# Moving five conditioning sums of the first layer from the feed-forward part's first products to its second products

## What was changed

In layer 0 the calls of `ada_now` after tiles 4 to 8 of the first products go; the one after the last tile stays. In the second products of layer 0 `ada_step` now acts on three of four pieces, where it acted on every second one. Layer 1 stays as it was.

```diff
@@ in ffn, behind tile(u, None), u = 0 to 8 @@
                 h = act.did(C.activation(phh[:, :, :], pf[:, :, :], ACT.Copy))
                 V.wait_ge(*h)
                 p_ready = dve.did(V.tensor_tensor(pll[:, :, :], pf[:, :, :], phh[:, :, :], ALU.subtract))
-                ada_now()
-            else:
+            if u >= 4 and layer == 1:
                 ada_now()
@@ in ffn, ahead of the second products @@
         gated_in = lambda k: pe.wait((s_gate, 5 * max(k + 1, KF - 2)))
-        ada["of"] = (3, 4) if layer else (1, 2)
+        ada["of"] = (3, 4)
         y = project((hh, hl), KF, sums[0:2], need=gated_in)
```

## The program it belongs to

```python
D_MODEL, SEQ, DEPTH, D_FF = 1024, 256, 2, 2816

def swiglu(x, w1, w3, w2):
    return (jax.nn.silu(x @ w1) * (x @ w3)) @ w2

def first_block(x, p, ...):
    for i in range(DEPTH):
        mix = mixer_mla_sb(x, ...) if i % 2 == 0 else mixer_fox(x, ...)
        x = layer_norm(DEEPNORM_ALPHA * x + mix, ln1_g[i], ln1_b[i])
        x = layer_norm(DEEPNORM_ALPHA * x + swiglu(x, ffn_w1[i], ffn_w3[i], ffn_w2[i]), ln2_g[i], ln2_b[i])
        x = x + jax.nn.sigmoid(x @ ple_w_gate[i] + ple_b_gate[i]) * (p[i] @ ple_w_proj[i])
    return x

def second_block(x, c, w_ada, b_ada, ...):
    mod = jax.nn.silu(c) @ w_ada[l] + b_ada[l]
    sh1, sc1, ga1, sh2, sc2, ga2 = jnp.split(mod, 6, axis=-1)
    ...
```

## Baseline

| | |
|---|---|
| median of three runs | 1722.66 us (1719.67 to 1726.52) |
| the profiled execution's own time | 1721.52 us |
| span of the profile | 1720.2 us |
| TensorE matmul busy (PE) | 1691.2 us, 98% |
| TensorE weight load busy (PEld) | 1496.3 us, 87% |
| VectorE busy (DVE) | 1283.2 us, 75% |
| ScalarE busy (ACT) | 969.9 us, 56% |
| GpSimd busy (POOL) | 234.6 us, 14% |
| granted TensorE clock | 0.997 of full speed |
| HBM, mean over the span | 184 GB/s |

### Profiler output for the unedited kernel

One profiled execution on the slowest core, in us unless ns is written; L12 is line 12 of the kernel. 1 busy time (PEld: TensorE's weight loads), 2 busy tenths in 40 slices (PEclk: granted clock), 3 DMA queues, 4 the chain that ended last, 5 costly groups with the idle time before them and its releaser, 6 DMA issues.

```text
span 1720.2 us, 30150 instructions
## 1 busy us (share of the span) xinstructions
PE 1691.2 (98%) x10170; PEld 1496.3 (87%) x10170; DVE 1283.2 (75%) x2549; ACT 969.9 (56%) x1798; POOL 234.6 (14%) x172
## 2 busy tenths in 40 slices
PE   9999999999999999989999999999999999999998
PEld 8888888799988888889899999999988888888886
DVE  5468877867788788867658766889987676666667
ACT  5746554466555544557454548988874544333333
POOL 2120000012100000322117883000000000000000
PEclk9999999999999999999999999999999999999999
DMA  7535767655547677544235555444445565555554
GB/s 246 182 131 155 259 213 273 219 169 212 198 151 270 208 278 259 161 152 146 86 129 178 173 182 169 139 147 145 139 146 189 189 195 184 195 195 191 191 193 146
DMA packets 86579, 317.50 MB, mean 185 GB/s; under 512 B 9664, under 2 KB 9936, under 8 KB 85968
## 3 DMA queue, kind: packets, MB, share of 16 engines
q1 hardware_dynamic: 77328, 279.48, 49.4%
q10 hardware_dynamic: 7200, 25.45, 4.0%
q0 software_dynamic: 1952, 11.25, 1.9%
HBM read 315.08 MB, written 1.05 MB: 184 GB/s over the span
## 4 chain that ended last, share of the span: by engine, by line
PE 66%; DVE 7%; ACT 2%; DMA 2%; issue 1%; POOL 0%; DVEq 0%; SPq 0%; ACTq 0%
PE bank L273 13%; PE bank L277 13%; PE bank L274 13%; PE bank L2337 10%; PE bank L2341 5%; PE bank L2575 3%; DVE wl L199 3%; PE bank L1250 2%; ACT wh L192 1%; DMA ring<-in_stream 1%; PE bank L1254 1%; DMA ada<-in_w_ada 1%; PE bank L622 1%; DVE ada L384 1%; PE bank L676 1%
## 5 line engine op out<-in xcount | busy, mean ns | idle before, releaser
L192 ACT ACTIVATE wh<-ring 128x1024 fp32r<-128x1024 f32 x526 | 555.6, 1058 | 537.8 <-PE bank L277 356.7
L199 DVE TENSOR_TENSOR wl<-ring,wh 128x1024 fp32r<-128x1024 f32 x468 | 572.8, 1226 | 281.7 <-ACT wh L192 280.4
L273 PE MATMUL bank<-wh,xs 128*128 128x512 f32 (+1 forms) x780 | 279.6, 358 | 2.1 <-DVE wl L199 0.8
L277 PE MATMUL bank<-wh,xs 128*128 128x512 f32 (+1 forms) x780 | 275.7, 353 | 0.0
L274 PE MATMUL bank<-wl,xs 128*128 128x512 f32 (+1 forms) x780 | 275.4, 353 | 0.0
L2337 PE MATMUL bank<-xs,wh 128*128 128x512 f32 x736 | 250.8, 402 | 0.0
L1250 PE MATMUL bank<-xs,wh 128*128 128x512 f32 x672 | 212.7, 396 | 3.1 <-DVE wl L199 3.1
L273 PE MATMUL bank<-xs,wh 128*128 128x256 f32 x616 | 177.4, 288 | 0.3 <-ACT fox_v L1127 0.2
L277 PE MATMUL bank<-xs,wl 128*128 128x256 f32 x616 | 174.3, 283 | 0.0
L199 POOL TENSOR_TENSOR wl<-ring,wh 128x1024 fp32r<-128x1024 f32 x57 | 138.5, 2432 | 262.1 <-ACT wh L192 168.6
L274 PE MATMUL bank<-xs,wh 128*128 128x256 f32 x616 | 174.2, 283 | 0.0
(11 more groups left out here) (505 smaller groups left out, 2845.7 us busy)
## 6 DMA issues: line engine op xcount, KB each, us to landing
ring<-in_stream SPq DMA_DIRECT2D x529, 512.0 KB, 3.4
ada<-in_w_ada ACTq DMA_DIRECT2D x48, 512.0 KB, 4.5
rows<-in_rows POOLq DMA_DIRECT2D x1, 2560.0 KB, 11.3
rows<-in_rows POOLq DMA_DIRECT2D x3, 512.0 KB, 5.9
con<-in_early POOLq DMA_DIRECT2D x1, 1374.0 KB, 14.4
x_feature_major<-in_x_fm SPq DMA_DIRECT2D x4, 256.0 KB, 6.2
x<-in_x_tm POOLq DMA_DIRECT2D x1, 1024.0 KB, 5.8
rows<-in_rows POOLq DMA_DIRECT2D x1, 1024.0 KB, 7.8
```

The source lines that it names most:

```text
L192: C.activation(wh[q % AHEAD][:, :], ring[slot][:, :], ACT.Copy).then_inc(s_high, 1)
L199: low.tensor_tensor(wl[q % AHEAD][:, :], ring[slot][:, :], wh[q % AHEAD][:, :], ALU.subtract).then_inc(s_low, 1)
L273: T.matmul(o, left[0], right[0], start=start, stop=False, skip_group_check=True)
L277: return T.matmul(o, left[1], right[0], start=False, stop=stop, skip_group_check=True)
```

## Measured

New time over old: 1.0031, so close to no change.

The changed kernel took 1727.88 us (median of 11 runs, 1723.84 to 1733.70) against 1722.09 us for the kernel before (median of 11 runs beside it). The ratio is 1.0031, with a 95% interval from 1.0019 to 1.0042: 0.3% slower. A second set of 12 runs, taken later with the experiments, gave 1725.54 us and a ratio of 1.0015, from 1.0004 to 1.0026. The loss is real, and it varies from run to run. The profiled execution took 1723.87 us and is one of the quickest of its eleven, so its trace shows less than the usual loss.

A forecast was written before the change was run, and what follows sets the result against it. The prediction took TensorE to bound the kernel where the change acts. It summed 1722.66 - 0.75 (idle time regained in the first products) + 0.8 (waits in the second products) = 1722.7 us, between 1718.5 and 1727.0 us.

The forecast's parts named there:

- 0.75 us was taken as the most: Layer 0's first products, 170 to 190 us: TensorE can get back at most the 0.75 us it idles there.
- the three pieces that are split ahead: Second products: three stream pieces are split ahead, so most waits for conditioning tiles and stream pieces are hidden from TensorE.
- the price of 0.8 us: Layer 0's second products: fifteen sums should cost plus 0.8 us, as in layer 1 with three sums to four pieces.
- the row of 0.8 us: Layer 1's second products: of VectorE's 6.5 us and ScalarE's 30.0 us of waits, only 0.8 us reached TensorE's matmuls.
- nothing behind them shifts in order: Behind layer 0's second products: order unchanged, because both layers' totals stay at sixteen and twenty-one sums.
- The strongest way to a slower end: Layer 0 has less slack: each of fifteen sums passes a 0.93 us wait to TensorE, giving 1736.6 us; slower by over 0.5%: 0.05.
- the 0.5% that was held most likely: Whole kernel: a time within 0.5% of the kernel before, given a chance of 0.92.

## Looking back

### Why the prediction was wrong

**The main cause.** Layer 0's last conditioning sums now stand, on VectorE and in order, right ahead of the normalization, on which TensorE's next transposes depend, and their tiles come late. VectorE waits for a tile (2.23 us in one trace, 2.09 us in another), sums it, and only then begins the normalization. TensorE idles ahead of the transposes 1.42 us in the first trace of the changed kernel and 4.38 us in another; in the kernel before it went from the last product to the transposes without idling. With no calls behind the last pieces, the kernel took 1722.54 us, a ratio of 1.0006 (0.9995 to 1.0017). The change as made took 1727.88 us and 1.0031 (1.0019 to 1.0042) in a first set of runs, 1725.54 us and 1.0015 (1.0004 to 1.0026) in a second. The second interval overlaps that of the kernel without those calls; over all 24 runs of the changed kernel the mean is 1726.64 us, against 1723.29 us for the eleven runs without them.

**Both halves are needed.** With five of the fifteen transfers left out and all sums kept, the ratio was 1.0001 (0.9992 to 1.0011). With all transfers kept and the sums cut to 64 of 1024 columns, it was 0.9998 (0.9987 to 1.0008). So it is neither bandwidth alone nor VectorE's load alone. A late tile costs when a long instruction has to follow it on the engine that the next stage waits for.

**Why the tiles are late is argued and not shown.** The transfers are busier: from 264 to 325 us the DMA share rose from 0.79 to 0.90, with 0.99 in the busiest ten microseconds, and the median time from the issue of layer 0's conditioning tiles to their landing rose from 4.54 to 5.31 us. But there is a rival. The tiles have two buffers, so a transfer can go out only when the sum two tiles earlier is over. In the first trace of the changed kernel 11 of the 14 transfers that depend on such a sum went out within 0.06 us of its end; in the kernel before none went out sooner than 0.42 us after it. The two tiles that VectorE waited longest for ahead of the normalization differ: that of the 2.23 us went out 1.34 us after its sum and took 6.95 us to land, that of the 2.09 us, in the other trace, went out at once (0.03 us) and took 5.57 us. Leaving out transfers and shortening the sums loosen this chain too. A third buffer was not tried, so how the lateness divides stays open.

**What was right.** That TensorE's idle time in the first products comes back: 0.75 us was taken as the most, and the first products went from 120.15 to 118.87 us, 1.28 us. The direction held, the bound did not. In all traces without those sums they last 118.86 to 118.89 us. That most waits for transfers are hidden by the three pieces that are split ahead was right for the middle of the second products: with the calls behind the last pieces alone taken out they are 60.34 us against 59.68 us. In the traces of the changed kernel single waits in the middle came through all the same (0.58 us at 304 us in one, 1.49 us at 306 us in another).

**The step that failed: the price of 0.8 us, read from layer 1.** The prediction priced fifteen sums beside the second products by layer 1, which has three sums to four pieces already, and took the idle time in front of TensorE's matmuls in the list of waits there. The same trace had a larger number. Layer 1's second products, at three sums to four pieces, lasted 61.15 us, and layer 0's, at one sum to two pieces, 59.68 us: 1.47 us for the same 22 pieces. In two places of layer 1 a matmul began 0.93 and 0.63 us after the one before it, where 0.23 us is usual, while the one before still counted as busy for a part of that time; that part is not in the row of 0.8 us, and the number of matmuls in ten microseconds (43 against 45) had shown it. In the three traces of the changed kernel layer 0's second products came to 61.11 to 61.83 us, 1.74 us more than before on average.

**What the sum left out: the end of the stage.** The prediction asked whether a wait comes through to the matmuls of the second products, and not what VectorE has to do next; that nothing behind them shifts in order was right, and it said nothing of when the normalization begins. The stretch from the second products to the transposes was put at no change, and this is the larger of the two misses. It was 3.54 us in layer 0 before and became 5.05, 7.92 and 3.95 us in three traces, 2.10 us more on average. So the sum was forecast as 0.75 us gained and 0.8 us lost; in the three traces it was 1.28 us gained, 1.74 us lost in the second products and 2.10 us lost behind them, 2.56 us in all. The baseline is one trace. In one more execution of the same code, with small matmuls added only behind it, the second products lasted 59.68 us and the normalization began 0.73 us earlier than before, counted from the start of the first products, so the loss does not come every time.

**The clock.** The strongest way to a slower end was seen in TensorE taking over every wait, at 1736.6 us, and not in the granted clock. In one run of the changed kernel TensorE idled 4.38 us ahead of the transposes, and the granted clock then was 1.2 GHz for 6.83 us, within which the transposes took 3.68 us instead of 2.20. In the other two traces, with idle times of 1.42 and 0.41 us there, it did not fall in layer 0. The Trainium skill, TensorE: Matmul & The Clock Gate, section "What's actually happening", says that "the default state is throttled, and activity releases the throttle"; the trace agrees, with its clock at 0.50 to 0.52 of full speed after the standstill and at 1.00 again behind 337 us. Over all 24 runs of the changed kernel the mean clock is 0.9951, over 75 runs of the kernel before, made beside the experiments, 0.9960. As an estimate, the clock's share missing, times the run's time, is 8.42 us against 6.96 us, so about 1.5 us of the 3.9 us between the two means (1726.64 and 1722.71 us) lie in the clock and 2.5 us in the delay itself, near the 2.56 us of the three traces. Most of this rests on the first eleven runs (0.9945); the second set, with 0.9956 against 0.9960 beside it, gives about 0.7 us. Filling the pause with twelve small matmuls gave a ratio of 1.0020 (1.0008 to 1.0033), but these matmuls themselves put off the transposes by about 2 us, so that run does not price the clock; the size of the clock's part is an estimate and not shown.

**What stays open.** One call more in the tail of the kernel before, whose transfers are less busy, gave 1.0013 (0.9998 to 1.0028), and one call less in the changed kernel 1.0013 (1.0001 to 1.0026). How the loss divides among the last three calls was not settled, nor what a third buffer for the tiles would give.

The time fell 0.9 us outside the range, and within the 0.5% that was held most likely; the second set's 1725.54 us would have lain inside the range.

### What to carry to other kernels

Side work on an engine that runs in order should end some pieces before the stage's last, because what comes next on that engine may be the one thing that all others wait for; a wait that is hidden in the middle of a stage is not hidden at its end. When a trace already has the planned density in another place, compare the length of the whole stage there, up to the first instruction of the next one, and not the waits in one row: layer 1 up to its transposes took 65.51 us against 63.22 us in layer 0, 2.29 us more, some of it four small matmuls. And where a side stream has two buffers, ask whether each transfer goes out at once when its buffer comes free; if so, there is no slack left, and a late tile is passed on.

### What the runs showed of the hardware

A sum of 1.22 us took 2.86 us when it began while GpSimd was making a low part (324.75 to 327.14 us); it ended at 328.22 us, 1.08 us after GpSimd, which is 0.14 us less than its usual length. In the kernel before it was the other way round: the sum had begun first, at 322.38 us, kept its 1.22 us, and GpSimd's low part took 3.06 us, where the median of its 57 is 2.40 us. The Trainium skill, SBUF — State Buffer, section "SBUF: two separate sides", calls the port pair of the two engines an exclusive lock, held for a whole instruction by the one that starts first. Both orders in these traces agree with it.

The same pause did not always cost clock. At about 757 to 762 us of the changed kernel's first trace, and at the same place in the second block of the kernel before, TensorE idles 2.19 us; the granted clock fell for 3.41 us in the first and did not fall there in the other.
